# One wait of TensorE moved: the ninth hidden unit of a SwiGLU slab waits for the last PSUM addition before it, not for the last but one

## The chip, the core and the metric

The kernel runs on one core of a Trainium2 chip. The metric is the device time of one execution in microseconds (us); three runs of the kernel before are shown. Names: TensorE (PE) multiplies matrices and writes PSUM, a memory of eight banks of 128 partitions by 512 float32; VectorE (DVE) and ScalarE (ACT) read PSUM and SBUF; SyncE (SP) issues the weight loads. The engines run on their own and meet at semaphores. An engine executes its own program in order, so a wait holds up everything behind it on that engine.

## The reference

One transformer block on 512 tokens of width 2048 in float32: attention with compressed, selected and windowed keys, then a SwiGLU feed-forward network of hidden width 5632. Only the second half bears on the change:

```python
def swiglu(h, wg, wu, wd):
    return (jax.nn.silu(h @ wg) * (h @ wu)) @ wd

x = x + nsa_mixer(h, ...)            # attention
h = rms_norm(x, norm_ffn_g[i])
x = x + swiglu(h, ffn_w_gate[i], ffn_w_up[i], ffn_w_down[i])
```

## The kernel before, in words

Each float32 operand is split into a high and a low part (`wh`/`wl` for weights, `hTh`/`hTl` for the normed input, `opsh`/`opsl` for combinations of the hidden activations), and each product is three matmuls (`mm3`, line 1201): high by high, high by low, low by high.

The feed-forward part runs over `SLABS = 11` slabs of 512 hidden columns. A slab has two kinds of units, each using one weight tile of 128 by 1024:

- A hidden unit `("g", j)`, j from 0 to 15, adds a quarter of the depth of the gate or the up projection into two PSUM banks; 2 x 4 x 3 = 24 matmuls of 128x512. Units 0 to 7 belong to the first 256 hidden columns and write banks 0 to 3; units 8 to 15 belong to the second 256 and write banks 4 to 7. Unit 8 (and every second one after it) writes banks 4 and 5, unit 9 banks 6 and 7.
- A down unit `("d", j)`, j from 0 to 13, multiplies a combination of the hidden activations of the slab before by a combination of down weights (seven products in place of eight, twice): 2 x 2 x 3 = 12 matmuls of 128x512 into two banks, 4 and 5 or 6 and 7 in turn (`down_bank`). When it is done, VectorE adds or subtracts the two banks into the output rows `x2`, which share the memory of `x_rows` (`down_out`, one 128x1024 operation at line 1134), and that operation increments `y_added`. There are 14 such additions in a slab.

Slab 0 holds only hidden units, a last stage only down units. The ten slabs between follow the order `MIXED`: g0, g1, d0, d1, then six times one hidden and two down units (the last of these is g7, d12, d13), then g8 to g15. So d12 (banks 4 and 5) and d13 (banks 6 and 7) come right ahead of g8, which writes banks 4 and 5, and g9, which writes banks 6 and 7. TensorE's `slab` (line 1578) guards the reuse of these banks. For a down unit with j of 2 or more it waits until the addition two down units earlier is done. Ahead of g8 and of g9 it has the wait that is changed here:

```python
if s and j in (8, 9):
    wait(pe, y_added, DOWN * s + j - 9, 2 * DOWN, i)
hidden_unit(n, j)
```

With `DOWN = 14` this is "all additions of this slab but the last", which is d12's, for g8, and "all additions", d13's too, for g9. `wait(eng, s, base, per, i)` waits until the semaphore has reached `base`, plus `i * per` inside the hardware loop over pairs of slabs.

VectorE walks through the same order. At the place of unit g7 it scales the up projection (line 1156), multiplies it with the activated gate (line 1159) and forms two differences (lines 1164 and 1165); then, as at every place, it makes the low part of the weight tile four places ahead (`wl`, line 711). At d12 it adds d12's banks (line 1134) and makes the next low part; at d13 it adds d13's banks and makes the operands of the next down units. ScalarE makes the high parts `wh` (line 427). Lines 711 and 1201 are helpers and appear for many tiles.

Of the kernel before, what the change touches and what calls it, by code (L numbers as in the profile page):

```python
# [33 lines left out]
G_UNITS, QUAD, DOWN = 16, 7, 14  # L34
# [36 lines left out]
def nsa_swiglu_block(nc, x, mix_g, ffn_g, w_in, b_gate, q_g, k_g, cmp_pos, cmp_w1, cmp_b1, cmp_w2,  # L71
# [5 lines left out]
    with ctx:  # L77
# [6 lines left out]
        def sem(name):  # L84
            return ctx.enter_context(nc.semaphore(name))
# [105 lines left out]
        y_added, stored = sem("y_added"), sem("stored")  # L191
# [10 lines left out]
        def wait(eng, s, base, per=0, i=0):  # L202

            eng.wait_ge(s, i * per + base if per else base)
# [994 lines left out]
        def _(pe):  # L1199
# [323 lines left out]
            def hidden_tiles(c):  # L1523
                pe.wait_ge(h2_ready, c + 1)
                if 0 < c < 3:
                    pe.wait_ge(h2T_lo, 4 * c)
                if c == 3:
                    pe.wait_ge(x2b_added, 16)
                for kk in range(4):
                    for t in range(TT):  # L1530
                        last = nc.tensor.transpose(bank(kk + 4 * (c == 3))[:, t * P:(t + 1) * P],  # L1531
                                                   h_rows[:, c % 2, t, kk * P:(kk + 1) * P], ident[:, :])
                    last.then_inc(h2T_banks, 1)
# [21 lines left out]
            def norm_bcast():  # L1555

                pe.wait_ge(r2_diag, 1)
                pe.wait_ge(h2T_lo, 13)
                for t in range(TT):
                    last = mm(bank(4)[:, t * P:(t + 1) * P], inv128[:, :], diag[:, t, :], True, True)  # L1560
                last.then_inc(rb_done, 1)

            def hidden_unit(n, j):

                for half in range(2):
                    columns_half(n, j % 8 // 2, half, j // 8 * 4 + j % 2 * 2 + half)

            def product(n, j):

                o, b = LEFT[j % QUAD], down_bank(j)  # L1570
                for tt in range(2):
                    for kk in range(2):
                        ts, at = slice(tt * P, (tt + 1) * P), slice(kk * 512, (kk + 1) * 512)
                        last = mm3(bank(b + tt), (opsh[:, kk, o, ts], opsl[:, kk, o, ts]),
                                   (wh[:, n % RING, at], wl[:, n % RING, at]), kk == 0 and j % QUAD in (0, 1, 3), kk == 1)
                last.then_inc(units_used, 1)

            def slab(order, n0, s, i):

                for p, (kind, j) in enumerate(order):  # L1580
                    n = n0 + p
                    wait(pe, lo_ready, n + 1, 2 * TURN, i)
                    if kind == "d":
                        if j < 3:
                            wait(pe, m_lo, 6 * s - 2 + j, 12, i)
                        if j >= 2:
                            wait(pe, y_added, DOWN * (s - 1) + j - 1, 2 * DOWN, i)
                        product(n, j)
                        continue
                    if s == 0 and j == 0:  # L1590
                        pe.wait_ge(h2T_lo, 12)
                    if s == 0 and j == 1:
                        hidden_tiles(3)
                    if s == 0 and j == 4:
                        norm_bcast()
                    if s == 0 and j == 6:
                        pe.wait_ge(h2T_lo, 16)
                    if s == 0 and j == 8:
                        pe.wait_ge(gs_ready, 1)
                    if s and j == 0:  # L1600
                        wait(pe, m_ready, 2 * (s - 1) + 1, 4, i)
                    if s and j in (8, 9):
                        wait(pe, y_added, DOWN * s + j - 9, 2 * DOWN, i)
                    hidden_unit(n, j)

            slab(UPS, F0, 0, 0)
            with pe.Fori(0, PAIRS) as i:
                for h in range(2):
                    slab(MIXED, F0 + G_UNITS + h * TURN, 1 + h, i)
            for s in (SLABS - 2, SLABS - 1):  # L1610
                slab(MIXED, F0 + G_UNITS + (s - 1) * TURN, s, 0)
# [31 lines left out]
```

## Time and profile before

| | us |
|---|---|
| median of 3 runs | 2363.88 |
| lowest and highest | 2363.34 and 2366.03 |
| the profiled execution, as timed | 2363.88 |
| its span, first to last instruction | 2361.8 |
| TensorE busy in the span | 2306.3 (98%) |
| VectorE busy | 1369.5 (58%) |
| ScalarE busy | 776.6 (33%) |
| mean granted clock of TensorE, as a share of full speed | 0.993 |

The profiled execution is one of the runs; 2.1 us of its time lie outside the span. A matmul of 128x512 is shown with 0.39 us, but matmuls overlap, and one starts every 0.23 us; the distance of starts is the measure of TensorE's pace. "Idle before" in square brackets is the engine's idle time ahead of an instruction and what ended it.

### The profile page before, as it was taken

The page shows a single profiled execution, that of the slowest core. Times are in us where ns is not written, and L with a number is a line of the kernel's source. Part 1 is how long each engine was busy: PE and PEld are TensorE (multiplying, and loading weights), DVE is VectorE, ACT ScalarE, POOL GpSimd, SP SyncE. Part 2 cuts the span into 40 slices and gives each one's busy share as a digit, 9 for nine tenths or more (in the row PEclk, how much of TensorE's full clock was granted, in tenths as well). Part 3 has the DMA queues.
Part 4 walks back from the last instruction along what each step waited for, and adds up shares of the span by engine and source line. Part 5 has one row for each costly group of instructions (what it writes and reads, how often), then busy time and mean ns, then how long its engine had stood idle before and what let it go on. Part 6 is the DMA issues. An engine that isn't in the chain of part 4 may idle for free.

```text
span 2361.8 us, 32061 instructions
## 1 busy us (share of the span) xinstructions
PE 2306.3 (98%) x12083; PEld 1972.2 (84%) x12083; DVE 1369.5 (58%) x2028; ACT 776.6 (33%) x1147; POOL 38.6 (2%) x44
## 2 busy tenths in 40 slices
PE   6999999999999999999999999999999999999998
PEld 6898888888889989888888888888888888888886
DVE  5333565666666556446474756656574656474757
ACT  4332344443443334323232322323232323222322
POOL 1000000000000000000000000000000000000000
PEclk8999999999999999999999999999999999999999
DMA  5443212212114222233333242323233323333323
GB/s 173 117 115 91 63 54 55 63 54 55 54 59 147 64 63 72 88 109 108 107 98 116 72 125 89 116 89 110 88 107 96 102 89 110 96 107 107 91 88 107
DMA packets 212942, 219.48 MB, mean 93 GB/s; under 512 B 12779, under 2 KB 186880, under 8 KB 211504
## 3 DMA queue, kind: packets, MB, share of 16 engines
q1 hardware_dynamic: 211856, 211.86, 29.4%
q0 software_dynamic: 928, 5.44, 0.7%
q8 instruction: 108, 1.77, 0.3%
q14 instruction: 50, 0.41, 0.1%
HBM read 213.05 MB, written 4.19 MB: 92 GB/s over the span
## 4 chain that ended last, share of the span: by engine, by line
PE 93%; DVE 4%; issue 1%; ACT 1%; DMA 1%; SPq 0%; DVEq 0%; ACTq 0%; POOL 0%
PE ps L1201 91%; PE ps L1495 1%; DVE wl L711 1%; DVE x_rows L1134 1%; DMA x_rows<-in_x_dram 0%; PE ps L1245 0%; PE ps L1487 0%; DVE nmax L976 0%; PE ps L1531 0%; DVE ptl L996 0%; ACT ptc L427 0%; DVE pbuf L990 0%; ACT sq L430 0%; DVE ffn_work L1165 0%; DVE x_rows L912 0%
## 5 line engine op out<-in xcount | busy, mean ns | idle before, releaser
L1201 PE MATMUL ps<-hTh,wh 128*128 128x512 f32 (+1 forms) x1968 | 769.0, 391 | 9.1 <-DVE ql L711 3.2
L1201 PE MATMUL ps<-hTh,wl 128*128 128x512 f32 (+1 forms) x1968 | 761.2, 387 | 0.0
L1201 PE MATMUL ps<-hTl,wh 128*128 128x512 f32 (+1 forms) x1968 | 760.4, 386 | 0.0
L711 DVE TENSOR_TENSOR wl<-raw,wh 128x1024 fp32r<-128x1024 f32 x298 | 363.3, 1222 | 348.4 <-ACT wh L427 347.2
L427 ACT ACTIVATE wh<-raw 128x1024 fp32r<-128x1024 f32 x298 | 315.2, 1060 | 533.0 <-PE ps L1201 490.0
L1201 PEld LDWEIGHTS ps<-hTh,wh 128*128 128x128 f32 x1968 | 371.4, 189 | 85.5 <-DVE x_rows L1134 5.7
L1201 PEld LDWEIGHTS ps<-hTh,wl 128*128 128x128 f32 x1968 | 370.7, 188 | 76.0
L1201 PEld LDWEIGHTS ps<-hTl,wh 128*128 128x128 f32 x1968 | 371.1, 189 | 71.1
L1201 PE MATMUL ps<-wh,opsh 128*128 128x512 f32 x616 | 240.6, 391 | 6.7 <-DVE opsl L711 3.8
L711 DVE TENSOR_TENSOR wl<-down,wh 128x1024 fp32r<-128x1024 f32 x132 | 161.4, 1223 | 137.8 <-ACT wh L427 137.8
L1201 PE MATMUL ps<-wl,opsh 128*128 128x512 f32 x616 | 240.2, 390 | 0.0
L1201 PE MATMUL ps<-wh,opsl 128*128 128x512 f32 x616 | 240.2, 390 | 0.0
L1201 PE MATMUL ps<-wh,hTh 128*128 128x256 f32 x768 | 222.9, 290 | 7.0 <-DVE x_rows L912 5.1
L427 ACT ACTIVATE wh<-down 128x1024 fp32r<-128x1024 f32 x132 | 137.2, 1055 | 277.4 <-PE ps L1201 158.9
L1201 PE MATMUL ps<-wh,hTl 128*128 128x256 f32 x768 | 219.3, 286 | 0.0
L1201 PE MATMUL ps<-wl,hTh 128*128 128x256 f32 x768 | 219.2, 285 | 0.0
L1134 DVE TENSOR_TENSOR x_rows<-x_rows,ps 128x1024 f32<-128x1024 f32 x154 | 187.5, 1218 | 29.6 <-PE ps L1201 29.6
L1201 PEld LDWEIGHTS ps<-wh,hTh 128*128 128x128 f32 x768 | 149.6, 195 | 8.1 <-issue 8.1
L1201 PEld LDWEIGHTS ps<-wl,hTh 128*128 128x128 f32 x768 | 149.4, 194 | 0.0
L1201 PEld LDWEIGHTS ps<-wh,hTl 128*128 128x128 f32 x768 | 149.2, 194 | 0.0
L1201 PEld LDWEIGHTS ps<-wh,opsh 128*128 128x128 f32 x616 | 115.9, 188 | 31.9 <-issue 7.9
L1201 PEld LDWEIGHTS ps<-wh,opsl 128*128 128x128 f32 x616 | 116.1, 188 | 24.4
(174 smaller groups left out, 2079.3 us busy)
## 6 DMA issues: line engine op xcount, KB each, us to landing
raw<-in_ffn_w_gate_dram SPq DMA_DIRECT2D x176, 256.0 KB, 3.1
raw<-in_ffn_w_up_dram SPq DMA_DIRECT2D x176, 256.0 KB, 3.0
down<-in_ffn_w_down_dram SPq DMA_DIRECT2D x176, 256.0 KB, 3.4
raw<-in_nsa_w_in_dram SPq DMA_DIRECT2D x164, 256.0 KB, 3.0
raw<-in_nsa_w_out_dram SPq DMA_DIRECT2D x64, 256.0 KB, 3.2
x_rows<-in_x_dram SPq DMA_DIRECT2D x4, 1024.0 KB, 12.6
raw<-in_nsa_cmp_w_dram SPq DMA_DIRECT2D x16, 256.0 KB, 3.1
x_rows<-in_x_dram POOLq DMA_DIRECT2D x4, 1024.0 KB, 5.9
```

The costliest lines, as they stand in the source:

```text
L427: return nc.scalar.activation(dst, src, ACT.Copy)
L711: nc.vector.tensor_tensor(dst, src, hi.bitcast(f32), ALU.subtract).then_inc(done, 1)
L1134: nc.vector.tensor_tensor(at, at, ps[:, down_bank(j):down_bank(j) + 2, :], op).then_inc(y_added, 1)
L1201: return nc.tensor.matmul(out_, a, b, start=start, stop=stop, skip_group_check=True)
L1495: last = nc.tensor.transpose(bank(4 + i % 2)[:, ks], pbuf[:, i % 2, ks], ident[:, :])
```

## The change

The wait ahead of g9 is dropped, and the wait ahead of g8 asks for `DOWN * s` additions, all fourteen of the slab, in place of `DOWN * s - 1`. So g8 waits for d13's addition, which it did not before; g9 follows g8 on the same engine and needs no wait of its own.

```diff
                     if s and j == 0:
                         wait(pe, m_ready, 2 * (s - 1) + 1, 4, i)
-                    if s and j in (8, 9):
-                        wait(pe, y_added, DOWN * s + j - 9, 2 * DOWN, i)
+                    if s and j == 8:
+                        wait(pe, y_added, DOWN * s, 2 * DOWN, i)
                     hidden_unit(n, j)
```

Nothing else differs: the same matmuls, additions, loads and order on every engine.

## Rows read from the trace of the kernel before

**Rows 1.** The page: busy us of each engine, share of the span, instructions

```profile
PE 2306.3 (98%) x12083; PEld 1972.2 (84%) x12083; DVE 1369.5 (58%) x2028; ACT 776.6 (33%) x1147; POOL 38.6 (2%) x44
```

**Rows 2.** Chain that ended last, in time: start, us, engine, line

```profile
1132.70 1.14 DVE wl L711
1133.83 1.14 DVE x_rows L1134
1135.02 122.71 PE ps L1201 x540
...
1260.72 122.72 PE ps L1201 x540
...
2266.41 43.80 PE ps L1201 x192
```

**Rows 3.** Timeline of VectorE around the first g8: start, us, line, tiles

```profile
1129.32 1.22 DVE L1156 TENSOR_TENSOR ffn_work<-ps,rbc 128x1024 f32<-128x1024 f32 x1 [1.82 <-PE ps L1201]
...
1132.61 1.22 DVE L711 TENSOR_TENSOR wl<-raw,wh 128x1024 fp32r<-128x1024 f32 x1
1133.75 1.22 DVE L1134 TENSOR_TENSOR x_rows<-x_rows,ps 128x1024 f32<-128x1024 f32 x1
1134.88 1.22 DVE L711 TENSOR_TENSOR wl<-raw,wh 128x1024 fp32r<-128x1024 f32 x1
1136.01 1.22 DVE L1134 TENSOR_TENSOR x_rows<-x_rows,ps 128x1024 f32<-128x1024 f32 x1
```

**Rows 4.** Timeline of TensorE at the same place: end of d13, start of g8

```profile
1134.33 0.39 PE L1201 MATMUL ps<-wh,opsl 128*128 128x512 f32 x1
...
1135.02 0.50 PE L1201 MATMUL ps<-hTh,wh 128*128 128x512 f32 x1 [0.30 <-DVE x_rows L1134]
```

**Rows 5.** Busy time, granted clock of the stretches between the g8 stalls, first and last of nine

```profile
core 0: us, PE busy (x) PEld busy (x) DVE busy (x) ACT busy (x) POOL busy (x), PEclk, DMA share, GB/s
1136.00:1258.71 122.71, 122.71 (x543) 101.61 (x543) 72.41 (x71) 36.03 (x36) 0.00 (x0) 1.00 0.33 101
...
2141.68:2264.39 122.71, 122.71 (x543) 101.61 (x543) 72.46 (x71) 35.94 (x36) 0.00 (x0) 1.00 0.33 101
```

**Rows 6.** Timeline of TensorE near the end, around its longest late pause

```profile
2314.00 0.47 PE L1201 MATMUL ps<-wh,opsh 128*128 128x512 f32 x1 [3.80 <-DVE opsl L711]
...
2314.54 0.53 PE L1201 MATMUL ps<-wh,opsl 128*128 128x512 f32 x1
...
2318.41 0.39 PE L1201 MATMUL ps<-wh,opsh 128*128 128x512 f32 x1
```

**Rows 7.** Granted clock (the column behind POOL) after that pause

```profile
2314.50:2315.00 0.50, 0.50 (x3) 0.35 (x2) 0.50 (x2) 0.00 (x0) 0.00 (x0) 0.65 0.00 0
...
2318.00:2318.50 0.50, 0.50 (x4) 0.43 (x3) 0.50 (x1) 0.00 (x0) 0.00 (x0) 0.94 0.00 0
```

**Rows 8.** Timeline of TensorE: shorter pauses, with what ended them

```profile
786.78 0.35 PE L1201 MATMUL ps<-wh,hTh 128*128 128x256 f32 x1 [1.11 <-DVE x_rows L912]
...
881.93 0.44 PE L1495 MATMUL ps<-ident,pbuf 128*128 128x128 f32 x2 [0.74 <-DVE pbuf L990]
...
884.25 0.36 PE L1201 MATMUL ps<-wh,hTh 128*128 128x256 f32 x1 [1.11 <-DVE x_rows L912]
...
2340.81 0.47 PE L1201 MATMUL ps<-wh,opsh 128*128 128x512 f32 x1 [1.68 <-DVE x_rows L1134]
```

**Rows 9.** Granted clock around those pauses (first three rows), and in one longer stretch

```profile
785.00:789.00 4.00, 2.89 (x22) 2.51 (x21) 3.89 (x9) 1.45 (x4) 0.00 (x0) 1.00 0.39 131
884.50:887.50 3.00, 3.00 (x16) 3.00 (x16) 2.89 (x8) 0.00 (x0) 0.00 (x0) 0.50 0.14 28
...
2340.50:2344.00 3.50, 3.19 (x14) 2.69 (x15) 3.50 (x5) 0.11 (x1) 0.00 (x0) 1.00 0.40 150
707.00:717.00 10.00, 10.00 (x48) 10.00 (x49) 6.93 (x14) 1.42 (x3) 5.22 (x2) 0.50 0.49 157
```

**Rows 10.** Who waited for whom on TensorE: us in total, times, longest

```profile
PE ps L1201 <- DVE x_rows L1134: 5.9, 12, 1.7
```

## The prediction

> **What bounds the kernel now.** I read four views, from coarse to fine. First the page: TensorE is busy 98% of the span [rows 1], so what matters is whether TensorE's program gets a pause it did not have; work on other engines counts only through that. Second, the chain that ended last. In the feed-forward part it is TensorE alone for 122.7 us, then a VectorE low part and a VectorE addition of line 1134, then TensorE again, with 540 matmuls in each run [rows 2]: g8 to g15 (8 x 24), and of the next slab g0 to g7 (8 x 24) and d0 to d12 (13 x 12). This link returns ten times: the releases are at 1135.02, 1260.72 and so on to 2266.41, which is nine periods in 1131.39 us, 125.71 us each. That is one per slab with down units, so it is the wait ahead of g8, the very wait that the change tightens. Third, the two engines at that place. TensorE starts d13's last matmul at 1134.33 and g8's first at 1135.02 with a pause of 0.30 us [rows 4]; the normal distance of starts is 122.71 / 540 = 0.227 us, so g8 comes 1135.02 - 1134.33 - 0.23 = 0.46 us later than it could. The pause ends with d12's addition, which runs from 1133.75 for 1.22 us, to 1134.97 [rows 3]; TensorE starts 0.05 us later. Fourth, the stretches between: nine stretches of 122.71 us show TensorE busy for all 122.71 us at full clock [rows 5]. Apart from this pause there is no idle time in a slab that could take up a delay.
>
> The point to see in [rows 3] is that VectorE is late there. From 1129.32 it has work without a gap worth speaking of: the scaling of g7's result, the product, two differences, then one weight low part, d12's addition, another low part, and only then d13's addition at 1136.01. d13's matmuls were over at about 1134.6, so d13's addition does not wait for TensorE but for its own queue, for about 1.4 us.
>
> **The change part by part.**
>
> The wait ahead of g9 goes. It costs nothing today: d13's addition is done at 1136.01 + 1.22 = 1137.23 [rows 3], and g9 starts 24 matmuls after g8, at 1135.02 + 24 x 0.227 = 1140.5. The wait is met 3.2 us early. What covers it is g8 itself. I put its removal at 0 for all ten slabs; the stretches of [rows 5] contain it and have no idle time to give back.
>
> The wait ahead of g8 now asks for d13's addition. It is served 1136.01 - 1133.75 = 2.26 us after d12's: one low part and one addition further on in VectorE's order [rows 3]. Neither depends on g8: the low part in between belongs to a tile loaded and rounded earlier, and d13's product was finished already. So g8 starts at 1137.23 + 0.05 = 1137.28 in place of 1135.02, and the pause becomes 0.30 + 2.26 = 2.56 us. Bounds: if VectorE were free at once, d13's addition could end at 1134.6 + 1.22 = 1135.8 and g8 would lose 0.8 us instead of 2.26; but nothing in the change makes VectorE earlier, as its work since 1129.32 was released by g7, which comes before the wait. So 2.26 it is. Queued behind the wait on TensorE is all of g8 to g15 and the next slab; the engines that wait for those (both split engines and the loads that follow them) only get more time. The second pause does not shrink the next one, since VectorE's late chain starts anew from g7 of each slab. Ten slabs: 10 x 2.26 = 22.6 us.
>
> What the pause does to TensorE's clock. This is the unknown term. The trace shows half clock (1.2 in place of 2.4 GHz) behind some pauses and not behind others. After the pause of 3.80 us that ends at 2314.00 [rows 6] the granted clock is 0.65 in the half microsecond from 2314.50 and 0.94 in that from 2318.00 [rows 7], so it is at half from about 2314.65 to 2318.06, 3.4 us. Its price: the tenth matmul start after 2314.54 is at 2318.41 [rows 6], 3.87 us for ten where full pace takes 2.27, a loss of 1.60 us. After a pause of 1.68 us at 2340.81 [rows 8] the clock stays at 1.00 [rows 9]. In between stands a pair of pauses, 0.74 and 1.11 us with a few transposes and small matmuls between: at 881.93 and 884.25 the clock then is at half, and around the pause of 1.11 us at 786.78, ahead of the same kind of unit, it is not [rows 8, 9]. So a pause need not be 3.8 us to bring the half clock, and the same pause may bring it once and not the next time. Ours is 2.56 us, with no matmul in it, longer than the 1.85 us of the pair and shorter than 3.80. Bounds: 0 of ten and 10 of ten pauses, 0 and 16.0 us. I take 8 of ten, 8 x 1.60 = 12.8 us, by the pair, which is the nearest row that shows a short pause enough, and because ours is longer and emptier than it.
>
> The page "TensorE: Matmul & The Clock Gate" of the Trainium skill, section "Why this matters for your kernels", advises against idle gaps of TensorE above about 3 us. Taken as a limit it would leave the clock alone at 2.56 us; this case's trace agrees at 3.80 us and disagrees at the pair of 0.74 and 1.11 us. What it would make of the sum is the first rival's.
>
> Sum: 22.6 + 12.8 = 35.4 us. The profiled execution took 2363.88 us, which is also the median of the three runs, so the forecast is 2363.88 + 35.4 = 2399.3 us, 1.5% more.
>
> **The rivals.**
>
> The clock holds. The ten pauses are too short, or seldom bring half clock; the pause of 1.68 us without any effect speaks for it, the pair against it. With none of ten the time is 2363.88 + 22.6 = 2386.5; with five, 2394.5. The rule of the page named above gives the first of these two.
>
> The half clock lasts longer. From 707 to 717 us it is at 0.50 for the whole stretch of 10 us [rows 9], three times as long as behind 2314. There the matmuls behind the pause are small ones; behind ours they are 24 of 128x512 and then 500 more, as behind 2314.00, so I think it unlikely. Three times 1.60 in each of ten slabs would be 48 us on top of 22.6, some 2434 us.
>
> The delay is taken up (the other side: not slower). It would need a later wait of TensorE in the slab that is today ended by something independent of TensorE, such as a weight load, and that lasts 2.26 us or more; then g8's delay would vanish in it, and the time would be 2363.88, within 0.2%. It decides from the point where such a pause exists, and [rows 5] show none, nine times over. The same would follow if d13's addition were already done when g8 starts, so that the change did nothing; [rows 3, 4] show it starting 0.99 us after g8.
>
> **How the numbers follow.** The forecast's case, six to ten pauses with half clock, 0.66; the clock holds or falls in five or fewer, 0.27; half clock much longer, 0.04; taken up, 0.03. The likeliest case alone spans 2363.88 + 22.6 + 9.6 = 2396.1 to 2363.88 + 38.6 = 2402.5. The range takes in the first rival down to no half clock at all and a microsecond at either end for run to run differences: 2385.5 to 2403.5. 0.2% is 4.7 us, about what a measurement of this kernel can tell from no change; all cases but "taken up" are above it. Slower 0.97, same 0.02, faster 0.01.
>
> **What the profile of the changed kernel would show.** The waits of TensorE for VectorE's line 1134, now 5.9 us over 12 times [rows 10], should be about 5.9 + 22.6 = 28.5 us. The chain should show a longer VectorE part ten times: low part, addition, low part, addition, 2.26 us more, and a pause of 2.56 us ahead of g8. Between these pauses TensorE should be busy throughout. VectorE's and ScalarE's busy time stays. The mean granted clock falls from 0.993, which is 17 us lost to half clock over the span, to (17 + 8 x 1.7) / 2397 below one, 0.987; 0.992 or more says that the clock held. The period of the slabs is 125.71 + 2.26 = 127.97 us where the clock held and 129.6 us where it did not, so the ten pauses can be told apart one by one.
>
> Wrong would make it: periods of still 125.7 us (taken up), a g8 that starts well before or after 2.26 us of delay (then VectorE's queue at that place is not what I read), a further pause later in the slab, or a number of half-clock stretches far from eight.

## The result, and the profile after

The changed kernel takes 2403.81 us (median of 4 runs, 2400.82 to 2406.51), the kernel before 2363.64 us beside it: ratio 1.0168, 95% interval 1.015 to 1.0185. That is 40.2 us more where 35.4 were forecast. The profiled execution took 2402.28 us.

The page of the changed kernel, first the span and then the busy time of each engine:

```profile
span 2400.2 us, 32051 instructions
...
PE 2323.5 (97%) x12083; PEld 1984.5 (83%) x12083; DVE 1369.7 (57%) x2028; ACT 776.9 (32%) x1147; POOL 38.6 (2%) x44
```

Against [rows 1] the same matmuls, additions and copies; VectorE and ScalarE are as busy as before, and TensorE's busy time rose by 17.2 us although its work is the same. So part of the loss looks like slower running and not like waiting. Who waited for whom on TensorE, the row of [rows 10]:

```profile
PE ps L1201 <- DVE x_rows L1134: 27.8, 11, 2.6
```

It was 5.9 us over 12 waits; 28.5 were forecast. The one wait fewer is a pause of 1.68 us near the end, at 2340.81 in [rows 8], which the changed kernel does not have. VectorE's timeline at the first g8 of the changed kernel, and TensorE's, to set beside [rows 3, 4]:

```profile
1133.87 1.22 DVE L1134 TENSOR_TENSOR x_rows<-x_rows,ps 128x1024 f32<-128x1024 f32 x1
1135.00 1.22 DVE L711 TENSOR_TENSOR wl<-raw,wh 128x1024 fp32r<-128x1024 f32 x1
1136.13 1.22 DVE L1134 TENSOR_TENSOR x_rows<-x_rows,ps 128x1024 f32<-128x1024 f32 x1
```

```profile
1134.45 0.39 PE L1201 MATMUL ps<-wh,opsl 128*128 128x512 f32 x1
1137.40 0.50 PE L1201 MATMUL ps<-hTh,wh 128*128 128x512 f32 x1 [2.56 <-DVE x_rows L1134]
```

VectorE's order and pace have not moved; g8 now starts behind its second addition, 1136.13 + 1.22 + 0.05. The pause is 2.56 us, to the digit the one that was worked out. It comes ten times.

The chain that ended last, the rows that answer to [rows 2]:

```profile
1137.40 122.72 PE ps L1201 x540
...
1260.80 1.13 DVE wl L711
...
1264.12 1.22 DVE x_rows L1134
...
1265.39 121.89 PE ps L1201 x528
...
1395.27 124.29 PE ps L1201 x540
...
2302.31 45.41 PE ps L1201 x192
```

Read the distances between releases. From 1137.40 to 1265.39 it is 127.99 us, where the pause alone should give 127.97. From 1265.39 to 2302.31 there are eight periods of 129.62 us on average, 1.65 us more than the pause explains. And 540 matmuls take 122.72 us after the first pause, 124.29 after the third. The last row shows it for 192 matmuls: 45.41 us, and 43.80 in [rows 2].

The granted clock (the column behind POOL) in three microseconds behind the first, second, third and tenth pause, and then in a long stretch up to the second pause:

```profile
1137.40:1140.40 3.00, 3.00 (x13) 2.48 (x14) 1.87 (x5) 1.41 (x2) 0.00 (x0) 1.00 0.58 180
1265.50:1268.50 3.00, 3.00 (x8) 2.36 (x9) 1.88 (x5) 1.52 (x2) 0.00 (x0) 0.57 0.59 179
1395.50:1398.50 3.00, 3.00 (x8) 2.34 (x8) 1.88 (x5) 1.65 (x2) 0.00 (x0) 0.52 0.53 166
...
2303.00:2306.00 3.00, 3.00 (x10) 2.37 (x9) 1.88 (x3) 2.01 (x2) 0.00 (x0) 0.59 0.34 119
...
1140.50:1262.50 122.00, 122.00 (x540) 100.98 (x538) 70.54 (x66) 34.62 (x35) 0.00 (x0) 1.00 0.31 95
```

Thirteen matmuls in three microseconds at full clock, eight at half. Nine of the ten pauses are followed by half clock, all but the first; between pauses TensorE is busy throughout, so nothing took the delay up and no further pause came.

The profiled execution's span is 38.4 us longer. Between the first and the last of the ten releases it is (2302.31 - 1137.40) - 1131.39 = 33.5 us: nine pauses, 9 x 2.26 = 20.3, and eight half-clock stretches, 8 x 1.65 = 13.2. The first release comes 2.38 us later than before, 2.26 for its pause and 0.12 from ahead of the feed-forward part. The last stretch, from the tenth release to the end, is 97.9 us instead of 95.4: 1.6 for the ninth half-clock stretch, and the rest from a load of down weights near the end. The chain at that load, first of the kernel before, then of the changed one:

```profile
2326.82 3.44 DMA down<-in_ffn_w_down_dram
...
2332.52 1.22 DVE t L1105
```

```profile
2364.26 4.39 DMA down<-in_ffn_w_down_dram
...
2370.91 1.22 DVE t L1105
```

The load took 0.95 us more in this execution, and VectorE's sum behind it came 6.65 us after its start, not 5.70.

### The profile page after: what moved, and what is told of

Same layout as the page of the kernel before. It is cut to its first block, busy times and chain, and to the rows that moved or that the text cites. A ratio compares the mean times of both kernels' runs of the same rounds, so it can differ in the third digit from the quotient of the medians.

```text
span 2400.2 us, 32051 instructions
## 1 busy us (share of the span) xinstructions
PE 2323.5 (97%) x12083; PEld 1984.5 (83%) x12083; DVE 1369.7 (57%) x2028; ACT 776.9 (32%) x1147; POOL 38.6 (2%) x44
## 4 chain that ended last, share of the span: by engine, by line
PE 92%; DVE 5%; issue 1%; ACT 1%; DMA 1%; DVEq 0%; SPq 0%; ACTq 0%; POOL 0%
PE ps L1201 90%; PE ps L1495 1%; DVE wl L711 1%; DVE x_rows L1134 1%; DMA x_rows<-in_x_dram 0%; DVE ffn_work L1159 0%; DVE ffn_work L1156 0%; PE ps L1245 0%; PE ps L1487 0%; DVE nmax L976 0%; PE ps L1531 0%; DVE ptl L996 0%; ACT ptc L427 0%; DVE pbuf L990 0%; DVE ffn_work L1165 0%
```

## The experiments

All times are medians, and each is compared with the kernel before run beside it on the same chip: 2365.65 us for the first four, 2364.29 us for the other four.

**1. The same wait, with the engine kept at work.** Eight matmuls are added ahead of the wait. They write a PSUM bank whose contents are spent, so no result changes; the added wait on `m_ready` makes sure that VectorE has read that bank.

```diff
                     if s and j == 8:
+                        wait(pe, m_ready, 2 * s + 1, 4, i)
+                        for _ in range(8):
+                            mm(bank(0), hTh[:, 0, 0:P], hTl[:, 0, :], start=True, stop=True)
                         wait(pe, y_added, DOWN * s, 2 * DOWN, i)
```

> The changed kernel, with eight matmuls of 128x512 added ahead of the changed wait in each of the ten slabs; they work on the input's first tile and write PSUM bank 0, whose contents are spent there, so they change no result. They take 8 x 0.227 = 1.8 us and end before d13's addition does, so g8 starts when it started in the changed kernel. Theory A (the loss is 10 x 2.26 us of waiting plus 1.6 us for each half-clock stretch behind a pause): the pause shrinks to about 0.8 us, the half clock behind the ten pauses goes, and the time is 2363.6 + 22.6 = 2386, with a period of 127.9 us. Rival B (the loss beyond 22.6 us is not the clock's, but some other delay that comes with a late g8): the time stays at 2402 to 2404.

Measured: 2387.33 us, 21.7 more than before (ratio 1.0093, 1.0077 to 1.011). The added matmuls follow d13 without a gap (its last one starts at 1132.88). TensorE's timeline at the first g8, and then the clock behind the first, third and tenth pause:

```profile
1133.10 1.98 PE L1201 MATMUL ps<-hTl,hTh 128*128 128x512 f32 x8
1135.83 0.50 PE L1201 MATMUL ps<-hTh,wh 128*128 128x512 f32 x1 [0.75 <-DVE x_rows L1134]
```

```profile
1136.00:1139.00 3.00, 3.00 (x14) 2.45 (x15) 1.87 (x5) 1.58 (x2) 0.00 (x0) 1.00 0.55 175
1392.00:1395.00 3.00, 3.00 (x14) 2.44 (x15) 1.87 (x5) 1.54 (x2) 0.00 (x0) 1.00 0.56 176
2288.00:2291.00 3.00, 3.00 (x13) 2.50 (x14) 1.87 (x5) 1.45 (x2) 0.00 (x0) 1.00 0.53 169
```

g8 is as late as in the changed kernel (the first period is again 127.99 us, 1135.83 to 1263.82), TensorE does more work, and the kernel is faster by what the clock cost. This separates the two terms: 21.7 us are the wait (22.6 forecast), and the remaining 15 to 19 (36.9 in experiment 3 and 40.2 in the changed kernel, less 21.7) are the empty pause. Rival B falls.

**2. The addition brought forward in VectorE's order.** In the changed kernel, the low part of the d12 place is made after d13's addition. VectorE's loop keeps it in a list and makes it later:

```diff
+HOLD = {("d", 12): ("d", 13)}
...
                         down_out(n, s, i, j)
+                        while held and (kind, j) == held[0][0]:
+                            _, split_, args = held.pop(0)
+                            split_(*args)
...
-                        (up_split if what == "g" else down_split)(n + RING, turn, i, unit)
+                        split_, args = (up_split if what == "g" else down_split), (n + RING, turn, i, unit)
+                        if order is MIXED and (kind, j) in HOLD:
+                            held.append((HOLD[kind, j], split_, args))
+                        else:
+                            split_(*args)
```

> The changed kernel, with VectorE's low part of the d12 place moved behind d13's addition. d13's addition then comes 1.13 us earlier. Theory A (VectorE's own queue sets the delay): the pause is 2.56 - 1.13 = 1.43 us, the wait costs 10 x 1.13 = 11.3 us, and at 1.43 us few of the pauses should bring half clock (1.68 us brought none in the trace of before): 2375, up to 2378 with two. Rival C (d13's addition waits for d13's matmuls or for their semaphore, not for VectorE's queue): the time stays near 2402.

Measured: 2376.71 us, 11.1 more than before (ratio 1.0047, 1.003 to 1.0064). VectorE and TensorE at the first g8 (the lines are shifted by the edit), and the clock behind the first and the tenth:

```profile
1132.99 2.35 DVE L1135 TENSOR_TENSOR x_rows<-x_rows,ps 128x1024 f32<-128x1024 f32 x2
1135.25 1.22 DVE L712 TENSOR_TENSOR wl<-raw,wh 128x1024 fp32r<-128x1024 f32 x1
```

```profile
1133.57 0.39 PE L1210 MATMUL ps<-wh,opsl 128*128 128x512 f32 x1
1135.39 0.50 PE L1210 MATMUL ps<-hTh,wh 128*128 128x512 f32 x1 [1.43 <-DVE x_rows L1135]
```

```profile
1135.40:1138.40 3.00, 3.00 (x13) 2.51 (x14) 2.68 (x5) 0.29 (x1) 0.00 (x0) 1.00 0.35 107
...
2277.70:2280.70 3.00, 3.00 (x13) 2.51 (x14) 2.59 (x5) 0.38 (x1) 0.00 (x0) 1.00 0.44 124
```

The two additions run back to back, the pause is 1.43 us, and none of the ten is followed by half clock. So the size of the wait was set by VectorE's queue, a low part and an addition, and not by d13's matmuls; rival C falls. 11.1 us is 10 x 1.13 and no price of the clock.

**3. The dropped wait put back.** g8 and g9 both wait for all fourteen additions.

```diff
-                    if s and j == 8:
+                    if s and j in (8, 9):
                         wait(pe, y_added, DOWN * s, 2 * DOWN, i)
```

> The changed kernel with the dropped wait ahead of g9 put back, so that g8 and g9 both wait for all fourteen additions. All theories of a served wait: as the changed kernel, 2400 to 2407, since g9 comes 5.4 us behind g8 and its wait is always met. A rival in which a met wait costs the engine time would make it slower by more than 2 us.

Measured: 2402.57 us, 36.9 more than before (ratio 1.0154, 1.0137 to 1.0171), within the changed kernel's own runs. Ten waits that are met cost nothing that can be measured here, where the two kernels can be told apart to some 3 us. This profile again has nine half-clock stretches behind ten pauses, the first without; the clock behind the second and the tenth:

```profile
1265.00:1268.00 3.00, 3.00 (x9) 2.32 (x8) 1.88 (x4) 2.00 (x2) 0.00 (x0) 0.52 0.49 156
2302.50:2305.50 3.00, 3.00 (x8) 2.36 (x9) 1.88 (x5) 1.62 (x2) 0.00 (x0) 0.55 0.49 167
```

**4. The kernel before, with d12's addition brought forward.** The wait is that of before. The list is that of experiment 2, with `HOLD = {("g", 7): ("d", 12)}`.

> The kernel before (g8 waits for d12's addition), with VectorE's low part of the g7 place moved behind d12's addition. The addition then ends at about 1133.8 instead of 1134.97, ahead of d13's last matmul. Theory A: the pause of 0.46 us in each slab goes and the time is 2363.6 - 4.6 = 2359.0. Rival: the moved low part delays the units it serves (g9 and g10, 8 and 13 us later), which would show as a new pause and at least as much time as before; the slack is several us, so I expect 2359.

Measured: 2358.64 us (6 runs), 7.0 less than before (ratio 0.9972, 0.9959 to 0.9984). This is faster than both kernels. VectorE at the first g8, and TensorE there:

```profile
1131.57 1.21 DVE L1135 TENSOR_TENSOR x_rows<-x_rows,ps 128x1024 f32<-128x1024 f32 x1
1132.70 2.36 DVE L712 TENSOR_TENSOR wl<-raw,wh 128x1024 fp32r<-128x1024 f32 x2
```

```profile
1133.29 0.39 PE L1210 MATMUL ps<-wh,opsl 128*128 128x512 f32 x1
1133.52 0.39 PE L1210 MATMUL ps<-hTh,wh 128*128 128x512 f32 x1
```

d12's addition ends at 1132.78, before d13's last matmul, and g8 follows d13 at the normal distance of 0.23 us; the ten links to VectorE are gone from the chain. From the first g8 to VectorE's scaling behind the last slab's g15 (line 1161, 1156 before) it is 2304.31 - 1133.52 = 1170.79 us, against 2310.24 - 1135.02 = 1175.22 before, 4.4 us less, about what nine pauses of 0.46 us come to. With the first pause that is 4.9 of the 7.0 us. The rest lies outside the slabs and within the interval of the ratio.

**5. A longer pause.** g8 of the changed kernel also waits for an operand two steps later in VectorE's order.

```diff
                         wait(pe, y_added, DOWN * s, 2 * DOWN, i)
+                        wait(pe, m_lo, 6 * s + 2, 12, i)
```

> The changed kernel, with g8 held back further: it also waits until VectorE has written the low part of the second group of operands, two steps behind d13's addition. By the trace of before that is done at 1137.82 + 0.69 = 1138.51, so g8 starts 3.54 us later than before and the pause is 3.84 us. Theory A: 10 x 3.54 = 35.4 us of waiting, and every pause of this length brings half clock once, 10 x 1.6 = 16.0: before + 51.4, some 2416. Rival D (the half clock grows with the pause, so that it costs more than 1.6 us each): 2425 or more. Rival B (no price of the clock): before + 35.4, some 2400.

Measured: 2421.58 us, 57.3 more than before (ratio 1.0238, 1.0221 to 1.0255), 6 more than theory A gave. TensorE at the first g8, and the clock behind the first, second and third pause:

```profile
1139.83 0.50 PE L1201 MATMUL ps<-hTh,wh 128*128 128x512 f32 x1 [3.84 <-DVE opsl L711]
```

```profile
1141.00:1144.00 3.00, 3.00 (x9) 2.38 (x8) 2.36 (x2) 1.15 (x2) 0.00 (x0) 0.52 0.03 5
1271.00:1274.00 3.00, 3.00 (x8) 2.32 (x8) 1.91 (x2) 2.00 (x2) 0.00 (x0) 0.50 0.20 68
1401.60:1407.60 6.00, 6.00 (x15) 4.70 (x16) 2.61 (x3) 2.01 (x2) 0.00 (x0) 0.52 0.26 82
```

All ten pauses are followed by half clock, and behind the third, fifth, seventh and ninth it lasts 6.8 us instead of 3.4. It does not cost twice as much there, because it begins 1 us before the pause ends (the granted clock is 0.51 from 1400.50 to 1401.50, with no matmul in it) and only 5.8 us of it fall on matmuls. The chain shows the price, first for a stretch of 3.4 us, then for one of 6.8, against 122.71 without:

```profile
1139.83 124.33 PE ps L1201 x540
...
1401.57 125.43 PE ps L1201 x540
```

That is 1.6 and 2.7 us: 35.4 + 6 x 1.6 + 4 x 2.7 = 55.8. In the profiled execution another 1.3 us arose ahead of the first g8 and 1.0 us in the last stage, outside the slabs. Theory A's "once each" was wrong; rival D's direction was right, though the size was below its 2425.

**6. The longer pause, partly filled.** The matmuls of experiment 1 with the wait of experiment 5.

> As the kernel with the pause of 3.84 us, with the eight added matmuls on PSUM bank 0 at its start, 1.8 us of them, which change no result. g8 starts at the same point as without them. Theory A: an empty pause of 3.84 - 1.8 = 2.0 us is left; if the matmuls keep the clock up, before + 35.4, some 2400, and 16 us less than without them. Rival B: no difference from the kernel without them. A third outcome, half clock behind some of the pauses, would say that 2.0 us of idle time is still near what it takes.

Measured: 2404.94 us, 40.7 more than before (ratio 1.0167, 1.015 to 1.0184), 16.6 less than without the added matmuls. TensorE at the first g8, and the clock behind the first, second and fourth pause:

```profile
1135.20 1.98 PE L1201 MATMUL ps<-hTl,hTh 128*128 128x512 f32 x8
1139.20 0.50 PE L1201 MATMUL ps<-hTh,wh 128*128 128x512 f32 x1 [2.02 <-DVE opsl L711]
```

```profile
1139.50:1142.50 3.00, 3.00 (x9) 2.35 (x8) 1.90 (x2) 2.00 (x2) 0.00 (x0) 0.59 0.13 41
1270.10:1273.10 3.00, 3.00 (x13) 2.46 (x14) 1.87 (x3) 2.01 (x2) 0.00 (x0) 1.00 0.26 82
...
1529.00:1532.00 3.00, 3.00 (x8) 2.32 (x9) 1.88 (x3) 2.00 (x2) 0.00 (x0) 0.52 0.24 78
```

The third outcome: three of ten empty pauses of 2.02 us (the first, fourth and ninth) bring half clock. 35.4 + 3 x 1.6 = 40.2.

**7. A slightly longer pause.** As experiment 5, with `6 * s + 1`.

> The changed kernel, with g8 also waiting for the first low part of the operands behind d13's addition (0.42 us at 1137.14, done at 1137.56). g8 starts 2.59 us later than before, the pause is 2.89 us. Theory A: 25.9 + 9 or 10 x 1.6 = 40.3 to 41.9: some 2405 to 2407. Rival: if in the changed kernel the one pause of ten without half clock had to do with its length, all ten should have it here.

Measured: 2408.34 us, 44.1 more than before (ratio 1.0183, 1.0166 to 1.02). The pause is 2.89 us, and again nine of ten have half clock, all but the first; one of the nine lasts 6.8 us. So the exception is not made good by 0.3 us more, and the rival's count of ten did not come. The waits come to 25.9 us, the eight stretches between the releases to 14.3 (seven of 1.63 and one of 2.8), the ninth to 1.6, together 41.8. The other 2.3 us of the profiled execution lie in the last stage. The chain there:

```profile
2355.73 11.12 PE ps L1201 x36
...
2369.65 4.62 DMA down<-in_ffn_w_down_dram
```

The same 36 matmuls took 10.03 us in the kernel before and the same load 3.44. Behind the last stage's pause of 3.80 us the half clock lasted 6.8 us here, and 3.4 us there.

**8. The change in every second slab.**

```diff
-                    if s and j == 8:
-                        wait(pe, y_added, DOWN * s, 2 * DOWN, i)
+                    if s and j in (8, 9):
+                        wait(pe, y_added, DOWN * s if s % 2 else DOWN * s + j - 9, 2 * DOWN, i)
```

> The change in the five odd slabs alone; the five even ones wait as the kernel before does. Theory A: 5 x 2.26 = 11.3 us of waiting plus 1.6 us for each of the five pauses that brings half clock, 0 to 8.0: before + 11.3 to 19.3, some 2376 to 2384. If the half clock comes as often as in the changed kernel, with nine in ten, 2382. If it comes much less often, then one pause with half clock prepares the next, and the count is not a property of the pause alone.

Measured: 2381.05 us, 16.8 more than before (ratio 1.0071, 1.0054 to 1.0087). The chain shows slabs with and without half clock side by side, 540 matmuls each; the third row stands behind an unchanged wait, the others behind changed ones:

```profile
1134.81 122.73 PE ps L1201 x540
...
1388.85 124.34 PE ps L1201 x540
...
1516.19 122.71 PE ps L1201 x540
...
1644.17 124.34 PE ps L1201 x540
...
1899.75 122.75 PE ps L1201 x540
```

The pauses at 1134.81 and 1899.75 are of 2.56 us like those at 1388.85 and 1644.17, and behind them the matmuls run as behind an unchanged wait. Three of the five pauses bring half clock (the third is at 2153.47), at 1.63 us each (124.34 - 122.71): 11.3 + 4.9 = 16.2. The profiled execution took 2378.92 us, 14.6 more than before; its part ahead of the first g8 was 2.5 us shorter (1134.81 - 2.26, against 1135.02). In the changed kernel nine pauses in ten brought it. Three of five is too few to say that the wider spacing brings half clock less often, and that one pause with half clock prepares the next is not shown.

Pauses of one length, and how many of them were followed by half clock, over these profiles: 0.75 us, 0 of 10; 1.43 us, 0 of 10; 2.02 us, 3 of 10; 2.56 us, 9 of 10, 9 of 10 and 3 of 5; 2.89 us, 9 of 10; 3.84 us, 10 of 10, four of them twice as long. Outside the slabs, a pause of 2.21 us in the changed kernel's last stage, ended at 2374.53, was followed by half clock too.

## Why the prediction was right, and where it was short

**The wait that was dropped: right.** It was costed at nothing, and putting it back changed nothing (experiment 3).

**The wait that was tightened: right, in place and size.** A low part and an addition further on in VectorE's order, 2.26 us, a pause of 2.56 us, ten times. Bringing the addition forward by one low part gave back that low part's 1.13 us per slab and the clock's share with it (experiment 2), and the wait without its pause costs 21.7 us (experiment 1) against 22.6.

**Nothing takes it up: right.** TensorE is busy in the whole stretch between pauses, as [rows 5] said of before.

**The clock: the mechanism was right, the term was mis-sized.** It was 8 x 1.60 = 12.8 us. The profiled execution has nine such stretches at 1.65 us, 14.9 us. That filling the pause takes this term away is shown (experiment 1). The choice of eight rested on one pair of short pauses; that it came within one of nine was in part luck, since a pause 0.5 us shorter brought three in ten (experiment 6) and the same pause in every second slab three in five (experiment 8). The rival with no half clock at all, 2386.5 us, did not come. The page "TensorE: Matmul & The Clock Gate" of the Trainium skill, section "Why this matters for your kernels", advises against gaps above about 3 us. As a limit below which nothing happens this case's traces disagree: 2.56 us brought half clock 21 times in 25, and 2.02 us three times in ten.

**The rest of the kernel: missing from the sum.** Of the forecast's shortfall, 2402.28 - 2399.3 = 3.0 us in the profiled execution, the ninth stretch and the price of 1.65 make 2.1 (14.9 - 12.8), the load near the end 0.95, and 0.12 comes from ahead of the slabs; roundings make up the 0.2 by which these are over. The median lies another 1.5 us higher, 0.3 above the upper end of the range, 2403.5. That end allowed ten half-clock stretches and one microsecond for all else, which was too little. The changed kernel's runs differ by 5.7 us, those of before by 2.7 in the same comparison, and I had taken the spread of before for that of after.

What makes the runs differ is not shown. A count of half-clock stretches that changes from run to run is not enough as an answer: experiment 3, with the same waits, differs by 1.2 us over four runs, and experiment 4, without the pauses, by 4.8 over six. Over the ten profiled executions the moment of the first g8, less the added wait, lies between 1132.55 (1134.81 - 2.26, experiment 8) and 1136.29 us (1139.83 - 3.54, experiment 5), so the part ahead of the slabs alone differs by 3.7 us. The unprofiled runs have only a mean clock. It falls from 0.989 in the changed kernel's run of 2400.82 us to 0.986 in that of 2406.51, but in experiment 6 a run of 2404.95 us has 0.943 and the same time as the others, so it decides nothing.

**Left open.** What decides whether a pause of 2 to 3 us is followed by half clock. The traces give a lead, on the first of the ten above all. In the changed kernel the mean granted clock of 0.57 over the three microseconds from 1265.50 puts the start of half clock at 1265.92, and 0.52 and 0.59 in the rows below put it at 1395.62 and 2303.54. These moments are 129.7 us apart, one step and eight, while they come 0.53, 0.35 and 1.23 us behind the releases: the release does not set them off. One step back from 1265.92 is 1136.21, in the middle of the first pause (1134.84 to 1137.40), the one without half clock; the others had ended by their moment. Experiment 3 gives the same: 1265.12 and 2302.80 are eight steps of 129.7 us apart, and one step back is 1135.41, in its first pause (1133.83 to 1136.39). So where in time a pause falls seems to count beside its length. This is inferred from places in the traces; no run moved a pause and left its length alone.

## What to carry to other kernels

A wait moved to a later producer costs what stands between the two in that producer's queue, not the producer's own duration; read it from the timeline of the engine that signals, and look whether it was already late. When the waiting engine is TensorE and the pause grows from tenths of a microsecond to two or three, add a second term for the clock behind it, and widen the range for its count, which a single earlier pause does not tell. If an engine that is otherwise idle part of the time is late at one wait, let it do first what the wait needs: moving one low part behind one addition made this kernel 7 us faster than it had been.

## What the runs showed of the hardware

Half clock came behind pauses well below 3 us, and its frequency rose with the pause: none of 20 at 1.43 us or less, three of ten at 2.02 us, all of ten at 3.84 us. One stretch at half clock takes 3.4 us and costs 1.63 us under dense 128x512 matmuls; behind pauses of 3.84 us four of ten last 6.8 us and cost 2.7, as they begin before the pause is over. Matmuls that compute nothing needed, put into the pause, kept the clock at 1.00 behind ten pauses of 2.56 us and saved 15 to 19 us in all, though they are extra work (experiment 1).
